# RWKV projections as three float32r passes, with Y's tiles in DRAM and the two directions' scan steps side by side

### What does this kernel compute?

```python
h  = rms_norm(x, norm_g[i]) * (1.0 + scale) + shift          # and hc for the context
y, yc = rwkv7_mixer(h, hc, rw_in[j], rw_mu[j], ...)
# in the mixer: h @ rw_in gives, for each of 8 pairs of heads, r, k, v and a gate g
# (128 columns each), and the low-rank inputs of decay and rate; r, k and v are mixed
# with their neighbours in time; a state of 64 x 64 a head is scanned over time in both
# directions; the output is normalised per head, a bonus added, multiplied by silu(g)
x  = x + gate * (y @ rw_out);  xc = xc + gate_c * yc
```

### Which lines change?

Input and weights of the projections are split in a head, rounded to float32r, and a remainder (`XH`, `XL`, `WH`, `WL`), and a projection is `WH XH + WH XL + WL XH`: 48 float32r matmuls in place of 16 float32 ones. The input's heads are made in `opening` on ScalarE, its remainders on DVE in place over `HN`. For each projection ScalarE copies the weight's head (128x1024) and DVE makes the remainder in two halves (128x512). Those of the next pair's K and R stand in the levels of `blocks_of`, those of V and G beside the scan. The heads take the place of Y's tiles 0 to 5 in the arena, so these tiles now share two places, go to DRAM after their last operation, and come back after the last projection. In the scan TensorE now turns to the fill only after the second direction's step, and the stated fill is 1.3 us a step in place of 1.55.

```diff
 opening, ScalarE
-                act.wait_ge(lora_done.h, lora_done.at(0, 1))
+                for k in range(KT):
+                    act.wait_ge((hn_a, hn_v)[k % 2].h, (hn_a, hn_v)[k % 2].at(k // 2, 1))
+                    nc.scalar.copy(XH[k], HN[:, k]).then_inc(x_hi.h, 1)
+                for j in range(2):
+                    act.wait_ge(pair_w[j].h, pair_w[j].at(0, 16))
+                    nc.scalar.copy(WH[j], W_pair[:, :, of_keys[j]]).then_inc(w_hi.h, 1)
+                act.wait_ge(lora_read.h, lora_read.at(0, KT))
 opening, DVE
+                for j in range(2):
+                    dve.wait_ge(w_hi.h, w_hi.at(0, j + 1))
+                    tt(WL[:, :, of_keys[j]], W_pair[:, :, of_keys[j]], WH[j].bitcast(F32), ALU.subtract).then_inc(w_lo.h, 1)
+                for k in range(KT):
+                    dve.wait_ge(x_hi.h, x_hi.at(0, k + 1))
+                    dve.wait_ge(lora_read.h, lora_read.at(0, k + 1))
+                    tt(XL[:, k], HN[:, k], XH[k].bitcast(F32), ALU.subtract).then_inc(x_lo.h, 1)
 rwkv
-        Y = a[0].rearrange("p (k n) -> p k n", n=T)
+        home = a[0].rearrange("p (k n) -> p k n", n=T)
+        Y = [home[:, k if k > 5 else 6 + k % 2] for k in range(PAIRS)]
+        stash = self.dram["y_stash"].rearrange("p (k n) -> p k n", n=T)
 SyncE
+                    if i > 1:
+                        sp.wait_ge(pair_done.h, pair_done.at(i - 2, 1))
+                        sp.dma_start(stash[:, i - 2], Y[i - 2]).then_inc(y_stashed.h, 16)
                 sp.wait_ge(proj_done.h, proj_done.at(PAIRS, 0))
+                sp.wait_ge(y_stashed.h, y_stashed.at(5, 16))
+                sp.dma_start(home[:, 0:6], stash).then_inc(y_back.h, 16)
 TensorE, project
-                    pe.wait_ge(w_ready[j].h, w_ready[j].at(i, 16))
+                    pe.wait_ge(w_lo.h, w_lo.at(i, j + 1))
                     for c0, n in BOTH:
+                        o = PS[:, b * 512 + c0:b * 512 + c0 + n]
                         for kt in range(KT):
-                            ins = mm(PS[:, b * 512 + c0:b * 512 + c0 + n], Wp[:, kt, col * P:col * P + P], HN[:, kt, c0:c0 + n],
-                                     start=kt == 0, stop=kt == KT - 1)
+                            wh, wl, xh, xl = WH[j % 2][:, kt], WL[:, kt, col * P:col * P + P], XH[kt][:, c0:c0 + n], XL[:, kt, c0:c0 + n]
+                            mm(o, wh, xh, start=kt == 0, stop=False)
+                            mm(o, wh, xl, start=False, stop=False)
+                            ins = mm(o, wl, xh, start=False, stop=kt == KT - 1)
...
-                            yield n / 597
+                            yield n / 740
 TensorE, scan_of
-                        owed += 1.55 if i + 1 < PAIRS else 0.8
-                        while owed > 0:
+                        owed += 1.3 if i + 1 < PAIRS else 0.8
+                        while d and owed > 0:
                             owed -= next(fill, 3)
 ScalarE
+                def head(i, j):
+                    act.wait_ge(w_ready[j].h, w_ready[j].at(i, 16))
+                    nc.scalar.copy(WH[j % 2], Wp[:, :, columns_of[j] * P:columns_of[j] * P + P]).then_inc(w_hi.h, 1)
 streams_of: head(i, V_) after the four rates; head(i, G_) after take_projection(i, R_)
 blocks_of, after level l:
+                        if i + 1 < PAIRS and l in (1, 2):
+                            head(i + 1, (K_, R_)[l - 1])
 blocks_of, before the copy of the outputs into Y[i]:
+                        if i > 1:
+                            act.wait_ge(y_stashed.h, y_stashed.at(i - 2, 16))
 DVE
+                def remainder(i, j, half, L):
+                    dve.wait_ge(w_hi.h, w_hi.at(i, j + 1))
+                    ks, cs = slice(4 * half, 4 * half + 4), slice(columns_of[j] * P, columns_of[j] * P + P)
+                    ins = tt(WL[:, ks, cs], Wp[:, ks, cs], WH[j % 2][:, ks].bitcast(F32), ALU.subtract)
+                    if half:
+                        ins.then_inc(w_lo.h, 1)
 beside_scan: remainder of V after shifted K, remainder of G after shifted R
 blocks_of, after the mask of Z at a level:
+                            if i + 1 < PAIRS and (l, e) in ((2, 0), (3, 0), (4, 0), (4, 1)):
+                                remainder(i + 1, (K_, R_)[l // 4], (l - 2) % 2 if l < 4 else e, L)
```

More of the change, by code:

```diff
@@ L196 @@
     "half_gate_ready": "am_done",
-    "lora_in_done": "pv_done",
     "lora_in_ready": "qk_normed",
@@ L225 @@
     "mk_masked": "lam_row",
+    "rw_w_hi": "kv_copied",
+    "rw_w_lo": "latents_copied",
+    "rw_x_hi": "gelu_ready",
+    "rw_x_lo": "pooled",
+    "lora_tile_read": "gate_normed",
+    "y_stashed": "mla_out",
+    "y_back": "max_ready",
     "x_sums_made": "streams_ready",
@@ L442, in opening @@
         hn_a, hn_v = sig("even_normed_ready"), sig("odd_normed_ready")
-        lora_done, own = sig("lora_in_done"), sig("dve_order")
+        own = sig("dve_order")
+        XH, XL, WH, WL = self.rw_split
+        x_hi, x_lo, lora_read = sig("rw_x_hi"), sig("rw_x_lo"), sig("lora_tile_read")
+        w_hi, w_lo, of_keys = sig("rw_w_hi", 4), sig("rw_w_lo", 4), (slice(P, 2 * P), slice(0, P))
         quarter = lambda x: [self.signals[n].h for n in SIGNALS[x::4]]
@@ L521, in _ @@
                             ins = mm(bank(2 * j + c, n), W_lora[:, k, j * P:j * P + P], HN[:, k, c0:c0 + n], start=k == 0, stop=k == KT - 1)
-                ins.then_inc(lora_done.h, 1)
+                    ins.then_inc(lora_read.h, 1)
             @block.scalar
@@ L581, in _ @@
                     ins.then_inc(hn_v.h, 1)
-                dve.wait_ge(lora_done.h, lora_done.at(0, 1))
+                for j in range(2):
[5 more added lines that the diff above has]
+                    tt(XL[:, k], HN[:, k], XH[k].bitcast(F32), ALU.subtract).then_inc(x_lo.h, 1)
                 nc.vector.tensor_copy(U[:, 0, 1:1 + LAT], bank(0))
@@ L586, in opening @@
         self.advance(1, consts_loaded, params_loaded, x_loaded, wkv_loaded, lw_ready, *w_ready, silu_ready, zeroed,
-                     sum_done, std_ready, rec_ready, rstd_done, gain_ready, lora_done)
+                     sum_done, std_ready, rec_ready, rstd_done, gain_ready)
         self.advance(TILES, rows_done, rows_copied, turned, added)
@@ L590, in opening @@
         self.advance(KT - 1, acc_ready)
-        self.advance(KT, hat_ready, sq_ready)
+        self.advance(KT, hat_ready, sq_ready, x_hi, x_lo, lora_read)
     def linear(self, name, x, segs, gate, C_norm, norm_at, also):
@@ L1187, in shift, with rwkv_split @@
         L(nc.vector.scalar_tensor_tensor(out[:, LAT:T], tmp[:, LAT + 2:T + 2], mu, U[:, LAT + 3:T + 3], ALU.mult, ALU.add))
+    def rwkv_split(self):
+        y, land = KT * T + 2 * FT * 256, 44672
+        some, more, lo, h0, h1, wlo = self.overlay("rwkv", [
+            ("rw_x_hi", 6 * T, y), ("rw_x_hi2", 2 * T, land), ("rw_x_lo", KT * T, 0), ("rw_w_hi0", KT * P, land + 2 * T),
+            ("rw_w_hi1", KT * P, land + 2 * T + KT * P), ("rw_w_lo", 4096, KT * T)])
+        hi = [(some if k < 6 else more)[:, T * (k % 6):T * (k % 6) + T] for k in range(KT)]
+        return hi, self.x3(lo), [h.rearrange("p (k n) -> p k n", n=P) for h in (h0, h1)], wlo.rearrange("p (k n) -> p k n", n=512)
     def rwkv_arena(self):
@@ L1200, in rwkv @@
         nc, PS = self.nc, self.PS
-        HN = self.x3(self.HN)
         blk, ident = self.const("head_ones"), self.const("ident")
@@ L1279, in rwkv @@
         ada_added, back = sig("ada_tile_out0"), sig("residual_loaded", 32)
+        w_hi, w_lo, y_stashed, y_back = sig("rw_w_hi", 4), sig("rw_w_lo", 4), sig("y_stashed", 16), sig("y_back", 16)
         ADA = 8
@@ L1321, in _ @@
                 sp.wait_ge(back.h, back.at(0, 32))
+                sp.wait_ge(y_back.h, y_back.at(0, 16))
             @block.gpsimd
@@ L1414, in beside_scan @@
                         pe.wait_ge(o_ready.h, o_ready.at(gn, 1))
-                        yield from head_sum(2, Y[:, gn], osum_done)
+                        yield from head_sum(2, Y[gn], osum_done)
                     pe.wait_ge(rates_ready.h, rates_ready.at(nxt, 4))
@@ L1467, in beside_last_scan @@
                     pe.wait_ge(o_ready.h, o_ready.at(i - 1, 1))
-                    yield from head_sum(2, Y[:, i - 1], osum_done)
+                    yield from head_sum(2, Y[i - 1], osum_done)
                     yield from tile_rows(0)
@@ L1672, in last_norm @@
                     pe.wait_ge(o_ready.h, o_ready.at(gn, 1))
-                    for _ in head_sum(2, Y[:, gn], osum_done):
+                    for _ in head_sum(2, Y[gn], osum_done):
                         pass
@@ L1708, in take_projection @@
                     nc.scalar.activation(U[:, j, LAT + 3:T + 3], PS[:, b + LAT:b + T], ACT.Copy, scale=half_mu).then_inc(u_copied.h, 1)
+                def head(i, j):
+                    act.wait_ge(w_ready[j].h, w_ready[j].at(i, 16))
+                    nc.scalar.copy(WH[j % 2], Wp[:, :, columns_of[j] * P:columns_of[j] * P + P]).then_inc(w_hi.h, 1)
                 def centred_squares(gn):
```

(31 more changed lines are left out.)

### What did one profiled run look like?

One profiled execution on the slowest core, in us unless ns is written; L12 is line 12 of the kernel. 1 busy time (PEld: TensorE's weight loads), 2 busy tenths in 40 slices (PEclk: granted clock), 3 DMA queues, 4 the chain that ended last, 5 costly groups with the idle time before them and its releaser, 6 DMA issues. The chain is left out here.

```text
span 4394.4 us, 91329 instructions
## 1 busy us (share of the span) xinstructions
PE 4175.8 (95%) x40200; PEld 3540.3 (81%) x40200; DVE 2412.5 (55%) x3777; ACT 1622.6 (37%) x2881; POOL 153.9 (4%) x131
## 2 busy tenths in 40 slices
PE   6999999999899999899999989999999999989999
PEld 4667666667767777699999668999999999657998
DVE  3545555455323333376666455665676665646777
ACT  3323333323223444353333333433343333334443
POOL 0000000000000000000000030000000000020000
PEclk9999999999899999899999999999999999999999
DMA  4000000001544444211121111112112211111232
GB/s 159 18 18 23 23 22 17 18 14 41 221 149 161 166 160 148 96 68 68 68 77 71 39 46 49 68 68 77 68 49 69 76 68 70 69 56 58 104 108 77
DMA packets 74732, 332.21 MB, mean 76 GB/s; under 512 B 4577, under 2 KB 41826, under 8 KB 46050
## 3 DMA queue, kind: packets, MB, share of 16 engines
q1 hardware_dynamic: 74338, 326.37, 20.8%
HBM read 324.26 MB, written 2.10 MB: 74 GB/s over the span
## 5 line engine op out<-in xcount | busy, mean ns | idle before, releaser
L855 PE MATMUL banks<-x_hi,w_hi 128*128 128x384 f32 (+1 forms) x2496 | 806.9, 323 | 13.5 <-ACT ffn_tiles L966 6.4
L856 PE MATMUL banks<-x_lo,w_hi 128*128 128x384 f32 (+1 forms) x2496 | 802.6, 322 | 0.0
L857 PE MATMUL banks<-x_hi,w_lo 128*128 128x384 f32 (+1 forms) x2496 | 802.6, 322 | 0.0
L943 ACT CAST w_hi<-landing_all 128x512 fp32r<-128x512 f32 x768 | 457.6, 619 | 323.6 <-DVE landing_all L1042 300.0
L1034 DVE TENSOR_TENSOR w_lo<-landing_all,w_hi 128x512 fp32r<-128x512 f32 x768 | 515.6, 684 | 50.7 <-ACT w_hi L943 50.6
L855 PEld LDWEIGHTS banks<-x_hi,w_hi 128*128 128x128 f32 x2496 | 471.7, 189 | 23.8 <-DVE x_lo L1131 11.5
L856 PEld LDWEIGHTS banks<-x_lo,w_hi 128*128 128x128 f32 x2496 | 471.8, 189 | 0.3
L857 PEld LDWEIGHTS banks<-x_hi,w_lo 128*128 128x128 f32 x2496 | 471.8, 189 | 0.0
L855 PE MATMUL banks<-g_hi,w_hi 128*128 128x384 f32 (+1 forms) x1232 | 421.3, 342 | 0.0
L856 PE MATMUL banks<-g_lo,w_hi 128*128 128x384 f32 (+1 forms) x1232 | 421.3, 342 | 0.0
L857 PE MATMUL banks<-g_hi,w_lo 128*128 128x384 f32 (+1 forms) x1232 | 421.2, 342 | 0.0
(11 more groups left out here) (440 smaller groups left out, 6730.6 us busy)
## 6 DMA issues: line engine op xcount, KB each, us to landing
landing_all<-in_w SPq DMA_DIRECT2D x132, 1024.0 KB, 4.8
arena_first<-in_ada_w SPq DMA_DIRECT2D x44, 2048.0 KB, 8.3
weight_ring_first<-in_rw_pair SPq DMA_DIRECT2D x32, 512.0 KB, 4.3
weight_ring_first<-in_da_head SPq DMA_DIRECT2D x8, 2048.0 KB, 12.7
landing_all<-in_w_in SPq DMA_DIRECT2D x12, 1024.0 KB, 4.8
weight_ring_first<-in_ada_w SPq DMA_DIRECT2D x4, 2048.0 KB, 11.4
landing_all<-in_w_out SPq DMA_DIRECT2D x8, 1024.0 KB, 4.9
x_res<-in_x_t SPq DMA_DIRECT2D x2, 2048.0 KB, 12.6
```

The costliest lines, as they stand in the source:

```text
L855: mm(o, wh, xh, start=first, stop=False, skip_group_check=onto)
L856: mm(o, wh, xl, start=False, stop=False, skip_group_check=onto)
L857: return mm(o, wl, xh, start=False, stop=last, skip_group_check=onto)
L943: nc.scalar.copy(SH[:, q % RING], raw(q)).then_inc(whi.h, 1)
```

### How long did it take before?

| | |
|---|---|
| time, median of 3 | 4389.34 us |
| profiled execution, its own time | 4396.22 us |
| its span | 4394.4 us |
| mean granted TensorE clock | 0.981 |
| PE busy | 4175.8 us (95%) |
| DVE busy | 2412.5 us (55%) |
| ACT busy | 1622.6 us (37%) |
| L1348 PE (the projections): 1024 records | 370.0 us busy |
| L1348: PE idle before it | 6.1 us |
| DMA | 332.21 MB, mean 76 GB/s |

### Faster or slower?

The edit saved 1.6% of the run time.

| | before | after |
|---|---|---|
| time, median of 4 runs | 4387.45 us (4384.69 to 4392.52) | 4321.7 us (4309.84 to 4326.81) |
| ratio, 95% interval | | 0.9842 (0.9827 to 0.9856) |
| profiled execution, its own time | 4396.22 us | 4309.84 us |
| its span | 4394.4 us | 4308.0 us |
| the projections on PE | 1024 records, 370.0 us busy | 3 x 512 records |

What follows compares the result with a forecast made beforehand. TensorE's work was taken to set the length of the mixer's stretches beside the scan; -64 (projections) +5 (after the scan) +1 (opening) -4 (paired steps) = -62 us, set at 4330 us for likely small waits, range 4308 to 4358.

Steps and rivals of the forecast that it cites:

- The main cause: Projections in the RWKV mixer: each holds TensorE 2.0 us less, times 32, 64 us saved, nearly all on the path.
- the prediction's terms without the scan steps: In the mixer: 64 us saved in projections, less 5 us after the scan and 1 us in the opening.
- The step that failed in size: In the scan: steps in pairs save switches between small and large products, perhaps 0.5 us a pair of heads, 4 us.
- The other step that failed: In all 32 projections of the mixer: 2.0 us saved in each, 64 us, nearly all on the path.
- the opening's growth: In the opening: about 1 us longer, since the last input remainder follows the last lora product.
- The split's work: Per projection, a ScalarE copy (about 1 us) and two DVE halves of 0.68 us, fitting among block levels and beside the scan.
- The 5 us taken off for the tail: After the scan, TensorE and DVE's chain to the streams end nearly together: some 5 us lost over all pairs.
- The way to slower: In the scan: DVE's filler between state updates stalls TensorE 1 us a step pair, 88 us, about 4413 us; slower 0.04.
- Y's trips through DRAM: Y's tiles going to DRAM and back: they run beside idle queues and were given no cost.

### Why the prediction came out nearly right

**The main cause: a projection holds TensorE some 2 us less, and TensorE's time there is the path's time.** The prediction read 10.43 us for a float32 projection and 8.4 for three float32r passes, and took the difference, 2.0 us, 32 times, as nearly all on the path. Measured were 8.58 and 8.44 us. With the three passes alone (scan steps left singly) the kernel was at ratio 0.9876 (0.9861 to 0.9891), 54 us faster (48 to 61), where the prediction's terms without the scan steps come to 58; with a fourth pass added to the whole change it was at 1.0036, 85 us slower than the change, where the pass's own time is 89 us. Behind the scan, where TensorE is busy without a gap, two projections saved 3.93 us (26.50 to 24.03 us, and a broadcast of 1.46 us that had moved in), where the prediction had 4.0. The Trainium skill says under "TensorE Precision Notes" of "FP8 and Floating Point Precision" that true FP32 takes four passes through the array and that there is a reduced precision with FP32 operands. The trace is near the four: 1.70 ns a column is 3.8 times the 0.45 of a float32r pass.

**The step that failed in size: "perhaps 0.5 us a pair of heads, 4 us" for the scan steps in pairs.** This term was a guess without a row. Placing both directions' steps together, alone in the kernel before, made it 19 us faster (ratio 0.9957, 0.9942 to 0.9972); a scan fell from 43.7 to 41.0 us, 2.7 us. In the kernel with three passes it was 1.9 us a scan, 15 us by the two ratios. The price of a step is 0.17 us to go over from a large product and 0.26 us for four small ones; two together cost 0.55 us in place of 0.86, 11 times a scan, or 3.4 us; a new wait of 0.6 us for ScalarE took the most of what is missing from it. The rows for this stood in the trace of before: the distance from the start of the last large product to the step, less its uninterrupted time.

**The other step that failed: the saving of 2.0 us held for all 32 projections.** Beside the scan, cut up by 22 single steps, K and R saved 1.5 us each and not 2.0 (43.7 to 39.3 us, less the broadcast that moved out). Of the missing 1 us, 22 interruptions at 0.47 us in place of 0.43 would be 0.9. In the first pair, four projections less the opening's growth should have brought the block products forward by 7 us; it was 2.1. TensorE waited 2.5 us at the opening's end (1.6 before, since the last input remainder came after the last low-rank product, as forecast) and 2.4 us before V (1.5 before; the step that it waits for stands behind ScalarE's copy of G's head). After each, its granted clock was 0.50, 1.2 GHz, for 3.1 and 5.4 us, and K took 10.15 us and V 11.30 in place of some 8.6; in the kernel before it had stayed at 1.00 there. With small products put into the two waits the clock was 1.00 behind both and the block products came 3.3 us earlier. Of these, 2.7 us lie behind V's start; the rest can't be put down to the first wait, since that execution was 1.6 us ahead before it and had the lower clock in R instead. In the kernel with three passes and single scan steps, whose first pair is the same program, the clock stayed at 1.00 after the first wait. The Trainium skill, "TensorE: Matmul & The Clock Gate", section "What's actually happening", has the same two levels and an idle array at the lower one.

**The split's work was priced rightly.** One head copy took 1.04 us on ScalarE, half a remainder 0.68 us on DVE. In the timeline of DVE in the changed kernel the half remainder stands between two masks of a level, 1.70 us apart, where they had been 1.66:

```profile
745.93 0.96 DVE L2023 TENSOR_TENSOR x_res<-banks,wkv_consts 128x768 f32<-128x768 f32 x1 [0.62 <-PE banks L1547]
746.81 0.68 DVE L1888 TENSOR_TENSOR rw_w_lo_rwkv<-weight_ring_first,rw_w_hi_rwkv 128x512 fp32r<-128x512 f32 x1
747.63 0.96 DVE L2023 TENSOR_TENSOR x_res<-banks,wkv_consts 128x768 f32<-128x768 f32 x1
```

With this work cut to 2 of 128 columns in 24 of 32 projections the time stayed (ratio 0.9837 against 0.9842); 0.4 us of each scan came back. The 5 us taken off for the tail were not needed: its saving was whole.

**The way to slower didn't come about.** It had DVE's filler between the two state updates hold TensorE up for 1 us in each of 88 step pairs. In one scan of the changed kernel two of TensorE's waits were for other engines, each 0.4 us, and neither was a step's wait for an update. Over all eight scans a step waited for DVE once, 0.9 us, and that was for the end of the block products.

**Y's trips through DRAM were given nothing, and the last pair doesn't bear that out.** The stores landed in 2.9 us. The load back landed in 9.0 us and ran at the start of the last pair. From there to the output projection it took as long as before, within 0.2 us, but by two differences that cancel. Block stretch and scan of the last pair, before and after:

```profile
1034.86:1096.04 61.18, 55.01 (x1901) 48.12 (x1903) 31.99 (x35) 23.34 (x42) 10.78 (x8) 0.97 0.18 72
1096.04:1132.15 36.11, 26.99 (x603) 19.75 (x598) 10.39 (x30) 4.96 (x13) 0.00 (x0) 0.84 0.79 289
```

```profile
963.17:1027.88 64.71, 55.52 (x1901) 48.61 (x1904) 32.01 (x35) 23.34 (x42) 10.79 (x8) 0.97 0.25 102
1027.88:1060.33 32.45, 23.82 (x604) 18.88 (x598) 10.95 (x31) 4.96 (x13) 0.00 (x0) 0.89 0.80 303
```

The block stretch was 3.5 us longer, with the same products. It took 63.7 to 67.0 us in the five traces with the load, and 61.2 and 62.0 in the two without. The scan was 3.7 us shorter, at a granted clock of 0.89 in place of 0.84, which the change has no known part in. The kernel wasn't run without the trips, so that the load is the cause isn't shown.

**What stays open:** the other seven block stretches were 8.3 us shorter in the changed kernel's trace, with the same products and more work on DVE. In the traces of the other kernels they summed to 414 to 418 us, in before to 420, and most of the differences are short waits of TensorE that nothing in the profile ends. Whether the change has a part in it wasn't settled; it may be chance.

**That the total came so near is in part luck.** The prediction took 59 us off the 4389 known then; 66 were measured. The projections gave some 12 us less than their 64 (1 us in each of seven scans, 5 in the first pair), and the last pair some 3 us less. Against that, the steps gave 15 to 19 us in place of 4, and the 5 us taken off for the tail weren't lost.

### What carries over to other kernels?

Where one engine is busy without gaps, price a change by the distance between the starts of the same kind of instruction elsewhere in the trace, and check the slope by adding work (one more pass) as well as by taking it away. An interruption of a stream of large matmuls costs more than its own records: read the last large product's length before it too, and put small independent products together. Where a change makes a wait of TensorE longer, look at the granted clock behind it: behind a wait that had grown by 0.9 us, to 2.4, three passes took 11.30 us in place of 8.61. Before a difference between two traces is put down to a change, compare the granted clocks of the stretches, and look whether a sum near zero holds two differences that cancel.

### What did the runs show of the hardware?

- A run of large float32 matmuls lost 0.17 us before a step of four 64x64 records, and a float32r run 0.09 us before and 0.11 us after one.
- A float32r pass of 128x256 started 0.12 us after the one before, one of 128x512 0.23 us: 0.47 and 0.45 ns a column, so 256 columns cost hardly more a column.
- Four kernels had the same waits of TensorE in the first pair, 2.5 us at the opening's end and 2.4 us before V. The granted clock was 0.50 behind the first in three of the four traces and behind the second in all four. Behind the waits of 1.6 and 1.5 us in the kernel before it stayed at 1.00. Elsewhere it also fell behind a wait of 1.0 us (in the kernel with the added small products, at 83.7 us), so the length of the last wait alone doesn't decide.
- It also fell in some scans of one execution and not in the same scans of another, making a scan mostly 1.4 us longer (38.8 for 37.4 us).
